# A hybrid decoder layer on eight cores: the depthwise convolution's operands laid out by GpSimd, its squares moved to VectorE, its taps cast on GpSimd and expanded by VectorE

**Profile.** The page is one execution under the profiler, slowest core; times in us unless marked ns, Lnnn a source line. Parts: engine busy times, 40 slices in busy tenths (PEclk is TensorE's granted clock), DMA queues, the critical chain, the costliest instruction groups (busy, mean ns, idle before and its releaser), DMA issues.

```text
span 1084.5 us, 17679 instructions; the slowest of 8 cores (1078.7 to 1084.5 us)
## 1 busy us (share of the span) xinstructions
PE 1025.4 (95%) x5362; PEld 494.2 (46%) x5362; DVE 613.9 (57%) x966; ACT 529.8 (49%) x705; POOL 142.4 (13%) x189
## 2 busy tenths in 40 slices
PE   3989999999999999999889999999999999999995
PEld 2444545454544454774334444444444444444442
DVE  2765455434431246677945656565656565656587
ACT  5544356576766768778983432222222222222143
POOL 1111033002300102531421210000000000000022
PEclk9989999999999999999999999999999999999997
DMA  8988254234412215523397933131313131312034
GB/s 269 308 233 242 86 136 123 85 98 113 127 50 55 64 35 128 143 67 116 100 275 183 217 92 113 35 117 40 117 39 117 40 117 39 117 40 78 1 136 175
DMA packets 74986, 126.42 MB, mean 117 GB/s; under 512 B 24048, under 2 KB 41072, under 8 KB 74352
## 3 DMA queue, kind: packets, MB, share of 16 engines
q1 hardware_dynamic: 57712, 121.05, 37.0%
q10 hardware_dynamic: 17184, 4.25, 2.4%
HBM read 103.65 MB, written 17.37 MB: 112 GB/s over the span
## 4 chain that ended last, share of the span: by engine, by line
PE 81%; DMA 5%; ACT 4%; DVE 4%; issue 4%; POOL 1%; ACTq 0%; SPq 0%; DVEq 0%; POOLq 0%
PE ps_JB L749 19%; PE ps_SA L768 19%; PE ps_SA L590 10%; PE ps_JB L651 10%; PE ps_OB L613 7%; PE ps_JB L646 4%; PE ps_SA L732 3%; ACT sb_BIG L867 2%; PE ps_JB L613 2%; DMA sb_BIG<-sb_BIG 2%; PE ps_SA L651 1%; DMA sb_BIG<-x_loc 1%; PE ps_TB L624 1%; DVE sb_BIG L1306 1%; PE ps_SA L646 1%
## 5 line engine op out<-in xcount | busy, mean ns | idle before, releaser
L867 ACT ACTIVATE sb_BIG<-ps_SA 128x1024 bf16<-128x1024 f32 (+1 forms) x288 | 278.3, 998 | 71.2 <-PE ps_SA L590 52.2
L768 PE MATMUL ps_SA<-sb_BIG 128*128 128x512 bf16 x1024 | 229.2, 381 | 3.7 <-DVE sb_BIG L1254 2.1
L749 PE MATMUL ps_JB<-sb_BIG 128*128 128x512 bf16 x1024 | 226.9, 379 | 1.0 <-ACT sb_BIG L912 1.0
L912 ACT ACTIVATE sb_BIG<-ps_JB 128x512 f32<-128x512 f32 x128 | 76.1, 596 | 293.0 <-PE ps_JB L749 289.5
L1306 DVE TENSOR_TENSOR sb_BIG<-ps_SA,sb_BIG 128x1024 f32<-128x1024 f32 x128 | 156.5, 1223 | 54.3 <-PE ps_SA L768 54.0
L590 PE MATMUL ps_SA<-sb_BIG 80*128 80x512 bf16 (+3 forms) x640 | 174.4, 353 | 12.7 <-ACT sb_BIG L867 11.0
L768 PEld LDWEIGHTS ps_SA<-sb_BIG 128*128 128x128 bf16 x1024 | 97.4, 98 | 129.9 <-issue 24.9
L749 PEld LDWEIGHTS ps_JB<-sb_BIG 128*128 128x128 bf16 x1024 | 100.0, 98 | 122.3 <-issue 1.9
L1254 DVE TENSOR_TENSOR sb_BIG<-sb_BIG 128x512 bf16<-128x512 f32 x128 | 88.3, 691 | 115.3 <-ACT sb_BIG L912 115.3
L613 PE MATMUL ps_OB<-sb_BIG 128*128 128x512 bf16 (+3 forms) x512 | 133.0, 350 | 3.5 <-DVE sb_BIG L1206 3.2
L651 PE MATMUL ps_JB<-sb_BIG 128*128 128x512 bf16 x544 | 133.7, 378 | 2.6 <-DVE sb_BIG L1168 2.6
(11 more groups left out here) (134 smaller groups left out, 944.6 us busy)
## 6 DMA issues: line engine op xcount, KB each, us to landing
sb_BIG<-w_m SPq DMA_DIRECT2D x32, 1024.0 KB, 5.9
sb_BIG<-x_loc SPq DMA_DIRECT2D x48, 512.0 KB, 6.1
sb_BIG<-w_in SPq DMA_DIRECT2D x10, 1024.0 KB, 14.2
y<-sb_BIG SPq DMA_DIRECT2D x15, 512.0 KB, 2.7
sb_BIG<-r_scratch SPq DMA_DIRECT2D x16, 256.0 KB, 4.4
sb_BIG<-k_scratch SPq DMA_DIRECT2D x8, 512.0 KB, 5.5
sb_BIG<-wtap SPq DMA_DIRECT2D x8, 512.0 KB, 5.1
sb_BIG<-w_out SPq DMA_DIRECT2D x8, 512.0 KB, 6.3
```

Source lines behind the costliest of these rows:

```text
L749: ins = pe.matmul(JB[ft % 2][:], lhsT=W1B[fb % 2][:, k, ft * 128:(ft + 1) * 128], rhs=HN[:, k, 512 * tc:512 * (tc + 1)], start=(k == 0), s ...
L768: ins = pe.matmul(SA[ti % 2][:, half * 512:(half + 1) * 512], lhsT=FF[:, ii % 2, ft, 128 * ti:128 * (ti + 1)], rhs=W2B[:, fb % 2, ft, half ...
L867: a_exp.on(act.activation(out=PTb[:, wi % 3, 0:w], in_=SA[wi % 2][:, 0:w], func=AF.Exp, scale=0.125))
L912: a_rl.on(act.activation(out=rl[:, ft % 2, :], in_=JB[ft % 2][:], func=AF.Relu))
```

**Old kernel.**

| what | before |
|---|---|
| time, median of 3 runs | 1087.35 us (1087.04 to 1088.05) |
| profiled execution, span of its slowest core | 1084.5 us (cores 1078.7 to 1084.5) |
| TensorE busy | 1025.4 us (95%) |
| VectorE busy | 613.9 us (57%) |
| ScalarE busy | 529.8 us (49%) |
| GpSimd busy | 142.4 us (13%) |
| convolution matmuls (L688, L689) | 429.8 to 492.0 us, 256 of them |

**Reference program.**

```python
xn = rms_norm(h, g_mix_norm[l]); proj = xn @ w_in[l]
q, k, v, u = jnp.split(proj, [512, 1024, 1536], axis=-1)     # u: 2 x 512 columns
attn = moba_attention(q, k, to_heads(v))                     # 8 heads x 64
# conv group
u = u + b_glu
a, gte = jnp.split(u, 2, axis=-1)
h_ = a * jax.nn.sigmoid(gte)
h_ = lax.conv_general_dilated(h_, w_dw, window_strides=(1,), padding=[(30, 0)],
         dimension_numbers=('NWC', 'WIO', 'NWC'), feature_group_count=512) + b_dw
conv = jax.nn.swish(layer_norm(h_, g_conv_ln, b_conv_ln))
h = h + jnp.concatenate([attn, conv], axis=-1) @ w_out[l]
h = h + jnp.square(jax.nn.relu(rms_norm(h, g_mlp) @ w_mlp_in[l])) @ w_mlp_out[l]
return rms_norm(h, g_final)          # x: (4, 4096, 1024) float32
```

**Change tried.** GpSimd reorders each transposed GLU tile from (sample group, channel) to (channel, sample group) in a padded layout with nine places for eight groups, the first one for the group before (`hp`); the scratch and `HT` take that layout, and VectorE fills the first place. The matmul's moving operand is then read in runs of eight bf16, and its output is contiguous in PSUM; the evacuation (`cv`) reads PSUM across instead. The factor 0.5 goes from the taps into the GLU (`sg`). The taps are cast to bf16 on GpSimd (`wb`), and VectorE copies four diagonal blocks from bf16 (`bd`). The buffer is zeroed as f32. The squares (`sqy`) go from ScalarE to VectorE. `hTb` and `hTt` have one buffer instead of two.

```diff
-    h_s = nc.dram_tensor("h_scratch", [4, 128, 8, 8, 32], BF16).ap()
+    h_s = nc.dram_tensor("h_scratch", [4, 128, 4, 576], BF16).ap()
...
+        hTb = cv.get([128, 512], BF16)
+        hTt = cv.get([128, 512], BF16)
+        hTp = cv.get([128, 2, 576], BF16)
+        hTs = hTp.rearrange("p a (c i s) -> p a c i s", c=32, i=2)
...
-        HT = cv.get([128, 2, 8, 9, 32], BF16)
+        HT = cv.get([128, 2, 4, 576], BF16)
+        HTc = HT.rearrange("p a h (c i s) -> p a h c i s", c=32, i=2)
...
-        at(5, ("bd", 0), ("hc", 0))
-        at(8, ("bd", 1), ("hc", 1))
+        at(4, ("wb", 0))
+        at(6, ("bd", 0), ("wb", 1))
+        at(7, ("hc", 0))
+        at(8, ("bd", 1))
+        at(9, ("hc", 1))
...
             if u % 2 == 1 and u // 2 + 2 < 8:
-                at(16 if u == 1 else s_[2] + 1, ("bd", u // 2 + 2))
+                at(s_[2] - 1, ("wb", u // 2 + 2))
+                at(s_[2] + 1, ("bd", u // 2 + 2))
...
-                at(s_[2] + 1, ("sqy", u // 4, 0))
-                at(s_[2] + 2, ("sqy", u // 4, 1))
+                at(14 + (3 * u + 5) * 40 // 48 + 2 if u < 15 else s_[2] + 2, ("sqy", u // 4, 0))
+                at(14 + (3 * u + 8) * 40 // 48 + 2 if u < 15 else s_[2] + 2, ("sqy", u // 4, 1))
...
-                    bv = bank[bank_of[item]].rearrange("p (i s c) -> p i s c", i=8, c=8)
+                    bv = bank[bank_of[item]].rearrange("p (k h i s) -> p k h i s", k=8, h=4, i=2)
                     for k in ((0, 1, 2), (3, 4, 5), (6, 7))[part]:
                         cl = 8 * (u % 4) + k
-                        dst = bv[:, :, :, k]
-                        pe.matmul(dst, lhsT=BD[:, (u // 2) % 2, cl % 16, 0, :], rhs=HT[:, ct % 2, :, 1:9, cl], start=True, stop=False)
-                        ins = pe.matmul(dst, lhsT=BD[:, (u // 2) % 2, cl % 16, 1, :], rhs=HT[:, ct % 2, :, 0:8, cl], start=False, stop=True)
+                        dst = bv[:, k]
+                        pe.matmul(dst, lhsT=BD[:, (u // 2) % 2, cl % 16, 0, :], rhs=HTc[:, ct % 2, :, cl, :, 1:9], start=True, stop=False)
+                        ins = pe.matmul(dst, lhsT=BD[:, (u // 2) % 2, cl % 16, 1, :], rhs=HTc[:, ct % 2, :, cl, :, 0:8], start=False, stop=True)
...
-                    act.wait_ge(v_s2.h, ct)
-                    a_sqy.on(act.activation(out=sq[:, cols], in_=yv[:, ct].rearrange("p b c -> p (b c)")[:, cols], func=AF.Square))
...
-                    v_bz.on(dve.memset(BD[:, 0].rearrange("p c a t -> p (c a t)"), 0.0))
+                    v_bz.on(dve.memset(BDw[:, 0], 0.0))
...
-                    for q in (1, 2, 3):
-                        v_bd.on(dve.tensor_scalar(out=BD[32 * q:32 * q + 32, k % 2, :, :, 32 * q:32 * q + 32],
-                                                  in0=wtap[32 * q:32 * q + 32, k % 2], scalar1=0.5, scalar2=None, op0=ALU.mult))
+                    for q in range(4):
+                        ins = dve.tensor_copy(out=BD[32 * q:32 * q + 32, k % 2, :, :, 32 * q:32 * q + 32], in_=wtb[32 * q:32 * q + 32, k % 2])
+                    v_bd.on(ins)
+                elif kind == "sqy":
...
+                    v_sqy.on(dve.tensor_tensor(out=sq[:, cols], in0=yc, in1=yc, op=ALU.mult))
...
-                    v_hc.on(dve.tensor_copy(out=HT[:, ct % 2, :, 0, :], in_=hal[:, ct]))
+                    v_hc.on(dve.tensor_copy(out=HTc[:, ct % 2, :, :, :, 0].rearrange("p h c i -> p h i c"),
+                                            in_=hal[:, ct].rearrange("p (h i) c -> p h i c", h=4)))
...
-                    v_ev.on(dve.tensor_tensor(out=yv[:, ct, :, 8 * g8:8 * g8 + 8], in0=bank[bank_of[item]].rearrange("p (b c) -> p b c", c=8),
+                    v_ev.on(dve.tensor_tensor(out=yv[:, ct, :, 8 * g8:8 * g8 + 8], in0=bank[bank_of[item]].rearrange("p (c b) -> p b c", c=8),
...
-                    v_u.on(dve.tensor_scalar(out=sg, in0=sg, scalar1=1.0, scalar2=None, op0=ALU.add))
+                    v_u.on(dve.tensor_scalar(out=sg, in0=sg, scalar1=0.5, scalar2=0.5, op0=ALU.mult, op1=ALU.add))
...
+                    if n >= 1:
+                        dve.wait_ge(p_hp.h, n)
+                    v_hT.on(dve.transpose(out=hTt, in_=hTb))
...
+                elif kind == "hp":
+                    n = item[1]
+                    own_done(p_hp)
+                    pool.wait_ge(v_hT.h, n + 1)
+                    if n >= 2:
+                        pool.wait_ge(d_ht[n % 2].h, 16 * (n // 2))
+                    for i in range(2):
+                        ins = pool.tensor_copy(out=hTs[:, n % 2, :, i, 1:9], in_=hTt[:, 256 * i:256 * i + 256].rearrange("p (s c) -> p c s", c=32))
+                    p_hp.on(ins)
...
-                    p_bd.on(pool.tensor_scalar(out=BD[0:32, k % 2, :, :, 0:32], in0=wtap[0:32, k % 2], scalar1=0.5, scalar2=None, op0=ALU.mult))
...
+                    p_wb.on(pool.tensor_copy(out=wtb[:, k % 2], in_=wtap[:, k % 2]))
...
-                    d_ht[n % 2].on(sp.dma_start(out=h_s[ct, :, 2 * c:2 * c + 2], in_=hTt[:, n % 2, :]), 16)
+                    d_ht[n % 2].on(sp.dma_start(out=h_s[ct, :, c], in_=hTp[:, n % 2, :]), 16)
```

More of the change, by code:

```diff
@@ L104, in build_program @@
         rc = sb("rc", [128, 2, 16])
-        BIG_BYTES = 222016
+        BIG_BYTES = 222080
         BIG = sb("BIG", [128, BIG_BYTES // 2], BF16)
@@ L173, in build_program @@
         rbc = cv.get([128, 2, 512], F32)
+        off_junk = cv.off
         junk = cv.get([128, 1024], BF16)
@@ L222, in build_program @@
         BD = cv.get([128, 2, 16, 2, 128], BF16)
+        wtb = BIG[:, off_junk // 2: off_junk // 2 + 2048].rearrange("p (k c a t) -> p k c a t", k=2, c=16, a=2)
+        BDw = BIG[:, off_F // 2: off_F // 2 + 8192].bitcast(F32).rearrange("p (a t) -> p a t", a=2)
         WO = BIG[:, off_F // 2: off_F // 2 + 8192].rearrange("p (k c) -> p k c", k=8)
@@ L262, in build_program @@
         d_cs = [sem("d_cs%d" % i) for i in range(2)]
-        p_const, p_vv, p_rs, p_vone, v_half = sem("p_const"), sem("p_vv"), sem("p_rs"), sem("p_vone"), sem("v_half")
+        p_const, p_vv, p_rs, p_vone, p_hp, v_half = sem("p_const"), sem("p_vv"), sem("p_rs"), sem("p_vone"), sem("p_hp"), sem("v_half")
         a_sq, a_wc, v_wc, v_xn, t_tr = sem("a_sq"), sem("a_wc"), sem("v_wc"), sem("v_xn"), sem("t_tr")
@@ L279, in build_program @@
         d_hl = [sem("d_hl%d" % i) for i in range(2)]
-        d_cvc, v_bz, p_bd, v_bd, v_hc, t_cv = sem("d_cvc"), sem("v_bz"), sem("p_bd"), sem("v_bd"), sem("v_hc"), sem("t_cv")
-        a_sqy, v_s1, v_s2, t_mom = sem("a_sqy"), sem("v_s1"), sem("v_s2"), sem("t_mom")
+        d_cvc, v_bz, p_wb, v_bd, v_hc, t_cv = sem("d_cvc"), sem("v_bz"), sem("p_wb"), sem("v_bd"), sem("v_hc"), sem("t_cv")
+        v_sqy, v_s1, v_s2, t_mom = sem("v_sqy"), sem("v_s1"), sem("v_s2"), sem("t_mom")
         v_lnm, p_lnr, v_ln, a_th, v_cv = sem("v_lnm"), sem("p_lnr"), sem("v_ln"), sem("a_th"), sem("v_cv")
@@ L386, in stage_groups @@
                 if job[1] == "a":
+                    G[min(n + 1, len(jobs))].append(("hp", glu_no[job]))
                     G[min(n + 2, len(jobs))].append(("hw", glu_no[job]))
@@ L409, in build_program @@
             job_half(0, 1, "Q", 2), ("km", 0), ("cw", 3, 1), job_half(1, 1, "Q", 2), ("oh",), ("bw", 0), ("qr", 0), job_half(0, 1, "Q", 3),
-            job_half(1, 1, "Q", 3), ("cw", 4, 0), ("tr", 9), ("gate", 0), ("mx", 0, 0), ("sq", 10), ("hw", 0), ("hw", 1), ("br", 0),
+            job_half(1, 1, "Q", 3), ("cw", 4, 0), ("tr", 9), ("gate", 0), ("mx", 0, 0), ("sq", 10), ("br", 0),
             job_half(0, 1, "g", 0), ("mx", 0, 1), ("cw", 4, 1), job_half(1, 1, "g", 0), ("mx", 0, 2), job_half(0, 1, "a", 0),
-            ("sq", 11), ("mx", 0, 3), ("ldx", 12), ("sel", 0), ("sc", 10), job_half(1, 1, "a", 0), ("hw", 2), ("von", 0),
-            job_half(0, 1, "g", 1), ("ldx", 13), job_half(1, 1, "g", 1), job_half(0, 1, "a", 1), ("bt", 0), ("sc", 11), job_half(1, 1, "a", 1),
+            ("sq", 11), ("mx", 0, 3), ("ldx", 12), ("sel", 0), ("sc", 10), job_half(1, 1, "a", 0), ("hp", 0), ("von", 0),
+            job_half(0, 1, "g", 1), ("ldx", 13), job_half(1, 1, "g", 1), job_half(0, 1, "a", 1), ("bt", 0), ("sc", 11), ("hw", 0), job_half(1, 1, "a", 1), ("hp", 1),
             ("tr", 10), job_half(0, 1, "g", 2), job_half(1, 1, "g", 2), job_half(0, 1, "a", 2),
-            job_half(1, 1, "a", 2), ("tr", 11), job_half(0, 1, "g", 3), job_half(1, 1, "g", 3), job_half(0, 1, "a", 3),
-            job_half(1, 1, "a", 3), ("hw", 3), ("ldx", 14), ("cs", 3), ("ldx", 15), ("ldx", 16),
+            job_half(1, 1, "a", 2), ("hw", 1), ("hp", 2), ("tr", 11), job_half(0, 1, "g", 3), job_half(1, 1, "g", 3), job_half(0, 1, "a", 3),
+            job_half(1, 1, "a", 3), ("hp", 3), ("hw", 2), ("hw", 3), ("ldx", 14), ("cs", 3), ("ldx", 15), ("ldx", 16),
         ]))
@@ L457, in build_program @@
             if u % 2 == 1 and u // 2 + 2 < 8:
-                at(16 if u == 1 else s_[2] + 1, ("bd", u // 2 + 2))
+                at(s_[2] - 1, ("wb", u // 2 + 2))
+                at(s_[2] + 1, ("bd", u // 2 + 2))
```

(93 more changed lines are left out.)

2 lines of the change are left out of this document (removed).

**Effect.** New time over old: 0.9952, so close to no change.

The changed kernel takes 1082.7 us against 1087.35 us before, a ratio of 0.9952 (95% interval 0.9938 to 0.9965): 4.65 us faster, where 13 us were forecast and 1067 to 1082 us was the range.

What follows compares the result with a forecast made beforehand. TensorE was taken to bound the convolution stretch and to stay the limit, ScalarE the stretch behind it. 13.8 + 2 - 2 - 1 gave about 13 us off 1087.35: 1074 us predicted, range 1067 to 1082 us.

Steps and rivals of the forecast that it cites:

- TensorE is the limit in the convolution stage, and the operand's layout holds the matmuls: 429 to 493 us: TensorE busy 63.2 of 64 us; strided operand and output, not weight load, hold the convolution back.
- 0.056 us for each matmul, so 13.8 us: Convolution's 256 matmuls: from 0.110 us to 0.056 us each, the gate matmuls' rate, taking 13.8 us off TensorE.
- TensorE would need 49 us and stays the limit: Convolution stretch after the change: TensorE about 49 us, ScalarE 41, so no other engine takes over.
- Two squares fewer on ScalarE behind the convolution give 2 us: 493 to 540 us, ScalarE the limit at 44.4 of 47 us: two squares of 1.05 us leave it, about 2 us gained.
- VectorE gives 1 to 3 us back: Both stretches: VectorE's added work makes some evacuations and LayerNorm steps late, costing 1 to 3 us.
- 85 to 95 us of work in about 95: VectorE's load over both stretches after gaining eight squares and exchanging expansions for bf16 copies; before, 86.5 of 111 us.
- the range of 0.35 to 0.7 us: Estimate for VectorE's bf16 copies, four per group, which replace expansions of 0.92 us each.
- The permutation has slack, at most a microsecond in all: GpSimd's permutation of the GLU output and its tap casts have slack before their readers, costing at most a microsecond.
- 13.8 + 2 - 2 for the two stages and 1 lost ahead of them: Sum: matmuls 13.8, ScalarE squares 2, less VectorE lateness 2 and GpSimd 1; about 13 us off 1087.35.

**Why the prediction was right in direction and wrong in size.**

**The main cause.** The kernel became faster because the convolution's 256 matmuls read their moving operand in runs of eight elements instead of 64 bytes apart: they follow each other after 0.033 us instead of 0.110. With that one stride put back alone, in the changed kernel, they are 0.11 us apart, the convolution stage takes 62.2 us as before (62.3), and the kernel takes 1089.93 us instead of 1082.7, more than before. The gain was 4.65 us and not 13 mainly because of something far from the convolution: the change had put the writes of the GLU tiles later in the DMA-issuing queue. With their old places alone the changed kernel takes 1077.43 us, 5.3 us less.

**TensorE is the limit in the convolution stage, and the operand's layout holds the matmuls: right.** The Trainium skill, in "SBUF — State Buffer", section "Door 1: The DMA port swizzle", speaks of 16-byte lines in SBUF that must be hit more than once for full bandwidth, and of 8-byte lines in PSUM, where an access that is not contiguous slows matmuls. The trace agrees for both in direction: 0.11 us with an operand step of 64 bytes, 0.056 us with only the output at a step of 32 bytes, 0.033 us with neither; the size of the lines is not shown.

**0.056 us for each matmul, so 13.8 us: mis-sized.** It was the rate of matmuls with 128 columns, used for 64. Measured is 0.033 us, about 19.7 us of TensorE. But the stage shrank by 10.0 us only, from 62.3 to 52.3. This is where the size of one engine's saving stops being the size of the gain: with the output's stride put back alone the matmuls were 0.056 us apart, TensorE had 5.9 us more to do, the stage took 52.5 us, and the kernel took 1080.43 us, no longer than the changed one.

**TensorE would need 49 us and stays the limit: wrong.** TensorE was full no longer. In the changed kernel it waited once for 3.3 us and four times for 3.4 us in sum for VectorE's evacuation of PSUM, and VectorE was busy 9.9 of every 10 us from 470 to 490 us. The long wait had a cause of its own: a cast of taps on GpSimd stood behind a normalisation that waits for a transfer, and VectorE's copies behind the cast. After such rests the granted clock is down: 0.83 over 450 to 460 us on the slowest core. With that cast four slots earlier alone the kernel took 1079.82 us, 2.9 us less, though TensorE's waits for the evacuation, shorter and more of them, came to 7.7 us in sum. What would make the stage shorter than the 50.7 us that it takes with both this cast and the writes moved was not tried.

**Two squares fewer on ScalarE behind the convolution give 2 us: not seen there.** That stage went from 75.7 to 74.9 us. With all the squares back on ScalarE alone it took 75.1 us, and the kernel took 1084.39 us, 1.7 us more, within the overlap of the intervals. Longer was the convolution stage itself, by 2.7 us: there the exponentials stood behind the squares, which waited 5.2 us for evacuations, and TensorE waited 3.6 us for exponentials.

**VectorE gives 1 to 3 us back: too little.** The prediction's own count, 85 to 95 us of work in about 95, left VectorE no room. TensorE saved about 19.7 us and the two stages shrank by 10.8 us together; between the two lie mostly the 6.7 us for which TensorE waited for the evacuation, and its lower clock behind them. The copies, 0.42 us each in the median, were in the range of 0.35 to 0.7 us. But beside GpSimd's normalisations four of them took 4.88 us. The Trainium skill, in "GPSIMD Engine Reference", section "Specifications", says that GpSimd's SBUF interfaces are shared with VectorE, with contention for some forms of VectorE instruction. The trace fits this: 1.40 us for one copy there in the median, 0.42 elsewhere. Which form the copies ran in is not shown.

**The permutation has slack, at most a microsecond in all: the step that failed.** The permutation itself is short (0.6 us for each half tile). Its place was not free. The prediction looked at how long it takes, not at what waits in order behind it. In the changed kernel the first writes were issued at 82.30 us instead of 76.57; the third permutation waited 9.1 us for the buffer; VectorE stood for 5.41 us at the transpose that had lost its second buffer; the x tiles for the next chunk were asked for 5.8 us later; and TensorE lost 3.2 us of work between 85 and 105 us and ran part of the rest below full clock. That made 4.3 us by 141 us, and the old places of the writes bring all of it back. Another 1.7 us were lost between 141 and 175 us, in the second chunk, where a transpose waits for a permutation again and TensorE rests 1.43 us more, and the old places do not bring these back. To the convolution it is 6.4 us where 1 was allowed. With the old places it was 2.9 us; beyond what the second chunk costs there is in it a wait for a load, of 0.5 to 1.8 us on seven of the eight cores, which the changed kernel shows on two. How much a second buffer for the transposed tile would save was not tried.

**The sum.** Convolution 10.0 us gained, rest of attention 0.8 us, stages ahead 6.4 us lost: 4.4 us in the profiled executions, with 4.65 us measured. The forecast was 13.8 + 2 - 2 for the two stages and 1 lost ahead of them. So of the 8.4 us that are missing, 5.4 were lost ahead of the convolution and 3.0 in and behind it. That the matmuls came out faster than forecast did not make up for any of it, as at 0.056 us each the kernel had been no slower. The direction was no luck: with the operand's stride put back alone the gain is gone.

**What to carry to other kernels.**

When small matmuls are slow, look at the step of the moving operand before the weight load, and read their rate from start to start: here 0.11 us against 0.033. When a step is put between a producer and its DMA, follow the in-order lists of every engine it touches, the DMA-issuing queue too, and ask what stands behind each new wait; here that cost more than the step itself, hundreds of microseconds ahead of the stage that the change was for. And price a saving by the next engine's load: once TensorE waited for VectorE, another 6 us saved on it bought nothing.

**What the runs showed of the hardware.**

- A 128x128 matmul of 64 bf16 columns with its own weight load starts 0.033 us after the one before, with operand runs of eight and contiguous output; 0.056 us with an output step of 32 bytes in PSUM; 0.11 us with an operand step of 64 bytes, with or without the output step. The two strides do not add.
- The granted clock fell after TensorE rested: 0.87 over 85 to 95 us and 0.83 over 450 to 460 us on one core of the changed kernel, 1.00 in the first of these stretches with the queue's order put back. Microsecond by microsecond it was 1.00 in the rest itself (450 to 453 us, where TensorE was busy 0.06 us of three), 0.50, the lower of the two levels, from 455 to 457 us, when TensorE was full again, and 1.00 at 458 us.
- A bf16 copy of 32x1024 on VectorE takes 0.42 us, and 1.40 us in the median beside a GpSimd multiplication of 64x512, which itself took 1.26 us in most cases.
